# Moving the rotary multiply-adds of the retention heads from VectorE to GpSimd in a two-layer hybrid attention, retention and expert kernel

### What does this kernel compute?

```python
def rotary(x, pos):
    half = x.shape[-1] // 2
    inv = 1.0 / (R_ROPE_BASE ** jnp.linspace(0.0, 1.0, half, dtype=jnp.float32))
    ang = pos[:, None] * inv[None, :]
    cos, sin = jnp.cos(ang)[None, :, None, :], jnp.sin(ang)[None, :, None, :]
    x1, x2 = x[..., :half], x[..., half:]
    return jnp.concatenate([x1 * cos - x2 * sin, x1 * sin + x2 * cos], axis=-1)

def mixer_layer(x, ...):            # 512 tokens, D_MODEL 1024
    proj = rms_norm(x, norm_g) @ w_in
    aq, ak, av, rq, rk, rv, rg, gate_a, gate_b = jnp.split(proj, IN_SPLITS, axis=-1)
    ya = sliding_attention(aq, ak, av, ...) @ w_br_a      # 16 heads of 64, 2 KV heads, chunks of 64
    yb = retention(rq, rk, rv, rg) @ w_br_b               # 4 heads of 256; rotary on rq and rk
    merged = jax.nn.sigmoid(gate_a) * ya + jax.nn.sigmoid(gate_b) * yb
    return x + merged @ w_out

for l in range(2):                  # DEPTH
    x = mixer_layer(x, ...)
    x = hier_moe(x, ...)            # 32 SwiGLU experts of width 512, two of them per token
```

### Which lines change?

The six tensor_tensor operations of every pair of rq or rk tiles, each of 128x512 float32, are issued by GpSimd instead of VectorE: 16 pairs and 96 operations over both layers. The operands and the order within a pair stay the same, with a semaphore wait after each two. GpSimd begins a pair as soon as ScalarE has copied its second tile, where VectorE had it behind the softmax work of that tile. The wait until the zeros that GpSimd sends out of `rot` have landed now stands in GpSimd's own stream.

```diff
-        rot_link = sem("rot_link")
-        zeroed = sem("zeroed")
+        link_p = sem("link_p")
@@ gpsimd
-            pl.wait_ge(zero_out, 16 * (MAXBLK * BLK // P - 1))
-            pl.wait_ge(y_out, 16)
-            pl.sem_inc(zeroed, 1)
             with pl.Fori(0, DEPTH) as l:
                 def W(s, per, c):
                     pl.wait_ge(s, l * per + c)
+
+                pairs = 0
+                n_raw = 0
+                for n, (kind, i, _) in enumerate(PLAN):
+                    if kind in ("rq", "rk"):
+                        n_raw += 1
+                    if kind in ("rq", "rk") and i % 2 == 1:
+
+                        buf = rqv if kind == "rq" else rk
+                        j = i - 1 if kind == "rq" else (i - 1) % 4
+                        a, b = buf[:, j, :], buf[:, j + 1, :]
+                        if pairs == 0:
+                            pl.wait_ge(zero_out, 16 * (MAXBLK * BLK // P - 1))
+                            pl.wait_ge(y_out, 16)
+                        W(rraw, 16, n_raw)
+                        pl.tensor_tensor(rot[:, 0, :], b, C("sin"), ALU.mult).then_inc(link_p, 1)
+                        pl.tensor_tensor(rot[:, 1, :], a, C("sin"), ALU.mult).then_inc(link_p, 1)
+                        W(link_p, 48, 6 * pairs + 2)
+                        pl.tensor_tensor(a, a, C("cos"), ALU.mult).then_inc(link_p, 1)
+                        pl.tensor_tensor(b, b, C("cos"), ALU.mult).then_inc(link_p, 1)
+                        W(link_p, 48, 6 * pairs + 4)
+                        pl.tensor_tensor(a, a, rot[:, 0, :], ALU.subtract).then_inc(link_p, 1)
+                        pl.tensor_tensor(b, b, rot[:, 1, :], ALU.add).then_inc(link_p, 1)
+                        W(link_p, 48, 6 * pairs + 6)
+                        pairs += 1
+                        pl.sem_inc(rot_done, 1)
@@ vector
-                def rotate(kind, j, raw):
-                    W(rraw, 16, raw)
-                    buf = rqv if kind == "rq" else rk
-                    a, b = buf[:, j, :], buf[:, j + 1, :]
-                    dv.wait_ge(zeroed, 1)
-                    dv.tensor_tensor(rot[:, 0, :], b, C("sin"), ALU.mult).then_inc(rot_link, 1)
...
-                    dv.sem_inc(rot_done, 1)
-                turned = [0]
@@ vector, in the loop over the tiles
-                    if kind in ("rq", "rk") and i % 2 == 1:
-                        raw = [q for q in range(NTILE) if PLAN[q][0] in ("rq", "rk")].index(n) + 1
-                        rotate(kind, i - 1 if kind == "rq" else (i - 1) % 4, raw)
                     split_low(n, True)
```

### What did one profiled run look like?

One profiled execution on the slowest core, in us unless ns is written; L12 is line 12 of the kernel. 1 busy time (PEld: TensorE's weight loads), 2 busy tenths in 40 slices (PEclk: granted clock), 3 DMA queues, 4 the chain that ended last, 5 costly groups with the idle time before them and its releaser, 6 DMA issues.

```text
span 2297.4 us, 31761 instructions
## 1 busy us (share of the span) xinstructions
PE 2127.7 (93%) x10294; PEld 1229.0 (53%) x10295; DVE 894.5 (39%) x1840; ACT 698.1 (30%) x1189; POOL 110.7 (5%) x195
## 2 busy tenths in 40 slices
PE   6999999999799999999579999999997999999993
PEld 4777677788633333333257776777885333333331
DVE  4685475435511111111247754844454111111112
ACT  3446544232211111111234466431331111111110
POOL 3000000000000000000200000000000000000002
PEclk9999999999899999999879999999997999999997
DMA  8622122225479999999912221221352999999994
GB/s 282 260 74 74 37 74 74 74 98 199 156 308 425 422 421 425 422 421 425 333 51 74 74 74 53 80 90 62 122 195 111 401 424 420 426 422 421 423 424 182
DMA packets 121678, 547.44 MB, mean 238 GB/s; under 512 B 16288, under 2 KB 18528, under 8 KB 105040
## 3 DMA queue, kind: packets, MB, share of 16 engines
q1 hardware_dynamic: 107168, 497.06, 54.1%
q0 software_dynamic: 14176, 49.09, 5.9%
q10 hardware_dynamic: 240, 0.09, 0.0%
HBM read 511.87 MB, written 36.44 MB: 239 GB/s over the span
## 4 chain that ended last, share of the span: by engine, by line
PE 81%; DVE 9%; ACT 5%; issue 4%; DMA 1%; POOL 1%; DVEq 0%; ACTq 0%; POOLq 0%
PE bank L780 33%; PE bank L853 19%; PE bank L823 10%; PE bank L870 10%; PE bank L832 2%; ACT hT L1057 2%; PE bank L681 2%; DVE ring_r L1155 2%; PE bank L692 2%; DVE rr L1145 1%; PE bank L662 1%; DVE rr L1279 1%; PE bank L648 1%; PE bank L637 1%; DMA hT<-results_by_slot,dest 1%
## 5 line engine op out<-in xcount | busy, mean ns | idle before, releaser
L780 PE MATMUL bank<-hT_r,ring_r 128*128 128x512 f32 x1632 | 535.6, 402 | 13.9 <-DVE ring_r L1155 7.8
L780 PEld LDWEIGHTS bank<-hT_r,ring_r 128*128 128x128 f32 x1632 | 310.4, 190 | 96.2 <-DVE ring_r L1155 20.3
L780 PE MATMUL bank<-X_r,ring_r 128*128 128x512 f32 x816 | 321.2, 394 | 0.0
L1155 DVE TENSOR_TENSOR ring_r<-ring,ring_r 128x1024 fp32r<-128x1024 f32 x166 | 202.2, 1224 | 143.7 <-ACT ring_r L928 136.8
L823 PE MATMUL bank<-hn,PT 128*64 128x512 f32 x1056 | 242.2, 601 | 8.4 <-DVE PT L1356 8.4
L1381 DVE TENSOR_TENSOR hT<-hT,bank 128x256 f32<-128x256 f32 x64 | 27.0, 422 | 569.5 <-ACT hT L1066 569.5
L853 PE MATMUL bank<-ring,hT 128*64 128x512 f32 x1024 | 225.3, 593 | 1.9 <-DVE hT L1364 1.9
L853 PE MATMUL bank<-mix,hT 128*64 128x512 f32 x1024 | 225.2, 592 | 0.0
L928 ACT ACTIVATE ring_r<-ring 128x1024 fp32r<-128x1024 f32 x166 | 173.1, 1052 | 57.2 <-PE bank L780 35.0
L780 PEld LDWEIGHTS bank<-X_r,ring_r 128*128 128x128 f32 x816 | 155.6, 191 | 33.8 <-issue 3.4
L823 PEld LDWEIGHTS bank<-hn,PT 128*64 128x64 f32 x1056 | 77.3, 139 | 161.0 <-issue 161.0
(11 more groups left out here) (195 smaller groups left out, 2367.2 us busy)
## 6 DMA issues: line engine op xcount, KB each, us to landing
mix<-in_w_up SPq DMA_DIRECT2D x32, 2048.0 KB, 17.2
mix<-in_w_gate SPq DMA_DIRECT2D x32, 2048.0 KB, 12.6
ring<-in_w_up SPq DMA_DIRECT2D x32, 2048.0 KB, 16.8
ring<-in_w_gate SPq DMA_DIRECT2D x32, 2048.0 KB, 11.8
ring<-in_w_down SPq DMA_DIRECT2D x32, 2048.0 KB, 14.2
mix<-in_w_down SPq DMA_DIRECT2D x32, 2048.0 KB, 15.0
ring<-in_w_in SPq DMA_DIRECT2D x28, 2048.0 KB, 7.9
results_by_slot<-hT POOLq DMA_DIRECT2D x128, 128.0 KB, 6.3
```

The costliest lines, as they stand in the source:

```text
L780: ins = pe.matmul(ps[:, :], stationary, moving, start=first and j == 0, stop=last and j == 2)
L1155: dv.tensor_tensor(w_r, w, hi.bitcast(F32), ALU.subtract).then_inc(lo_done, 1)
```

### How fast was the old version?

| | before |
|---|---|
| median of 3 runs | 2299.7 us (2298.93 to 2300.86) |
| profiled execution, its own time | 2298.93 us |
| profiled execution, span | 2297.4 us |
| PE busy | 2127.7 us, 93% |
| PE weight loads busy | 1229.0 us, 53% |
| DVE busy | 894.5 us, 39% |
| ACT busy | 698.1 us, 30% |
| POOL busy | 110.7 us, 5% |
| mean granted TensorE clock | 0.97 of full speed |

### Faster or slower?

New time over old: 1.0277, so slower.

With the rotation on GpSimd the kernel takes 2362.53 us (median of 4 runs, 2358.6 to 2367.22), against 2299.31 us before: a ratio of 1.0277, 95% interval 1.0248 to 1.0308, some 63 us slower. The execution with the trace took 2366.36 us, 4 us above that median, so the spans of the two traces lie 67 us apart.

The account below looks back on a forecast made before the run. The prediction took TensorE to bound the mixer stages where the rotation runs. From 2299.7 us it subtracted 4 us saved and added 13 us of waits behind a longer softmax chain, about 2308 us, range 2294 to 2324 us.

Parts of the forecast that it names:

- TensorE bounds these stages and VectorE's rotation lay in idle time, so taking it away saves 4 us: Mixer stages with the rotation: 66 us leaves VectorE's idle time; TensorE's shorter waits for probabilities and low weights save 4 us.
- GpSimd's own speed matters little: Rotated pairs on GpSimd: a pair takes 3 to 9 us, and TensorE needs it only eight tiles later.
- The chain has 1.86 us of room, and four operations with two SBUF inputs lose 0.7 us each, so TensorE waits 0.8 us per pair, 13 us in all: Softmax chain beside GpSimd's rotation: exclusion on SBUF makes it 2.7 us longer, so TensorE waits 13 us over 16 pairs.
- the 2.7 us of the estimate: Softmax chain of a pair's second tile: predicted lengthening if four two-operand VectorE operations each wait about 0.7 us.
- the fourth operation of the list: Softmax chain: the one weight correction among four two-operand VectorE operations, each taken to wait about 0.7 us for GpSimd.
- Nothing else is added: Whole kernel: the sum was 2299.7 - 4 + 13, about 2308 us, with no further term.

### Why was the prediction wrong: the right mechanism, with the clock left out and the chain sized too short?

The time was forecast at 2308 us, in a range of 2294 to 2324, slower for the reason that GpSimd would get in the way of the softmax chain: the short VectorE operations that turn the logits of an attention unit into probabilities, which TensorE then takes. The kernel measured 2362.53 us. The direction and the kind of mechanism held; the size was off sevenfold, by some 9 us forecast against 63 us.

The main cause of the slowdown is the overlap of GpSimd's rotation with the softmax chain of VectorE. It lengthens the chain by some 4.6 us in 16 tiles, and TensorE stands waiting 37.8 us for the probabilities instead of 5.9 us. TensorE's granted clock fell after most of these waits, and over the kernel the lower clock costs another 35 us (mean granted clock 0.956 against 0.970). With the same 96 GpSimd operations held back until VectorE had finished a chain, the kernel took 2295.83 us beside 2300.45 us before. With the rotation kept on VectorE but put inside the chain, so that GpSimd did no arithmetic, it took 2358.54 us.

- *TensorE bounds these stages and VectorE's rotation lay in idle time, so taking it away saves 4 us.* Held. With the rotation left out on both engines the kernel was 0.25% faster (interval 0.15 to 0.35), 3 to 8 us, and the waits of 5.9 us for the probabilities were gone.
- *GpSimd's own speed matters little.* Held in so far as no engine waited for the rotated tiles, and its operations took 1.3 us each, inside the bounds of 0.48 to 1.43 us. It matters in another way: in the unit traced closely each VectorE operation that was held up lasted to the end of the GpSimd operation beside it, so that length is what it could lose.
- *The chain has 1.86 us of room, and four operations with two SBUF inputs lose 0.7 us each, so TensorE waits 0.8 us per pair, 13 us in all.* This step failed. In that unit the three tiny operations with two inputs lost 0.67, 0.97 and 1.09 us, 2.7 us together. That is the 2.7 us of the estimate, but by luck: the fourth operation of the list, the subtraction that corrects the weights of a coming tile, lost nothing, as it had started first and GpSimd's operation waited for it, and the other three lost more than 0.7 us on average. What the sum lacked is the normalisation at the end of the chain, a tensor_scalar, which was not in the list and lost 1.91 us. That makes 4.6 us instead of 2.7, and since the room comes off first, 1.9 us of error in the chain turned a wait of 0.8 us into one of 2.5. Over the 16 pairs TensorE waited 37.8 us where 13 us had been forecast.
- *Nothing else is added.* This step failed too: the sum had no term for the clock. The changed kernel's trace shows the full clock up to a wait of 2.47 us, a mean of 0.64 over the 4.8 us that follow, which is 0.36 x 4.8 = 1.7 us lost, and the full clock again. Fourteen of the 16 waits for the probabilities, of 1.8 to 3.2 us, have a lower clock behind them, and in the 10 us behind each of the 16 some 29 us were lost in all. Over the whole kernel it was 35 us more than before, more than the 31.9 us of added waits themselves. The kernel before gave only a weak sign of it: it had four such waits of 1.4 us, and the 10 us behind them had a mean clock of 0.83 once and 1.00 three times.

That the two engines shut each other out for whole instructions, and do not merely slow each other, is shown by the ends: VectorE's 128x2 operations, 0.16 us alone, ended 0.02 us after the GpSimd operations that ran beside them, three times in a row, and a GpSimd operation that started 0.02 us behind a weight correction of 1.21 us took 2.33 us, 1.0 us longer than usual. The Trainium skill, SBUF — State Buffer, under Who interferes with whom, states just this, and that whichever issues first makes the other wait; the trace agrees. It also states there that a VectorE instruction with two SBUF inputs contends with a GpSimd instruction that reads SBUF, not with one that only writes, and that tensor_scalar can contend through its 2-port mode. The run with GpSimd doing only memsets agrees: 256 of them beside the chains left the two-input operations at 0.16 us (at most 0.163), while the tensor_scalar took up to 1.170 us where it took at most 0.290 us before. The prediction used that rule for the two-input operations and left out its clause on tensor_scalar, which was the largest loss of any line in the chain.

That the clock follows TensorE's standing still, and not GpSimd's work, is shown from both sides. The kernel with the rotation inside VectorE's chain had no GpSimd arithmetic, and the clock fell after 13 of its 16 waits, which cost 23 us more than before. The kernel with GpSimd's operations in the gaps had all of the arithmetic, and a mean clock of 0.966 to 0.972 in its ten executions, as the kernel before had (0.967 to 0.970). What decides that two of the 16 waits had no lower clock behind them stays open.

The tensor_scalar's share was not measured by a run of its own. By the traces the normalisation took 30.0 us more than before over the whole kernel, of 72.9 us by which all of VectorE's work got longer; what the kernel would take without that share is not shown.

### What carries over to other kernels?

Before work goes to GpSimd, list the VectorE operations that will run beside it, with two SBUF inputs or a tensor_scalar on SBUF, and charge each up to the length of a whole GpSimd instruction, however small it is (here 0.7 to 1.1 us on operations of 0.16 us, beside GpSimd operations of 1.3 us); if they lie in a chain that TensorE waits for, place the GpSimd work in VectorE's gaps instead (here 2362.53 us beside the chain, 2295.83 us in the gaps). Where a kernel is bound by TensorE at full clock, a new wait can cost more than its length: here 32 us more of waits, in pieces of 1.8 to 3.2 us, came with 35 us more lost to the lower clock, and with the rotation inside VectorE's chain 34 us of waits came with 23 us. Pieces of 1.4 us were followed by a lower clock only once in four. Work that an engine does in idle time is worth little to move: 66 us of VectorE's time cost 3 to 8 us of the kernel's.

### What did the runs show of the hardware that I had not expected?

A GpSimd tensor_tensor of 1.3 us delays a VectorE operation of 128x2 elements from 0.16 to up to 1.25 us, eight times its length. A wait of TensorE of 2.5 us was followed by a stretch at the 1.2 GHz level in which the matmuls of 512 columns, pipelined, came about every 0.43 us where they had come every 0.23 us; 1.8 us per wait were lost so, on average over the 16 (29 us / 16). And a memset by GpSimd was harmless to two-input operations, none of which changed beside 256 of them, but not to a tensor_scalar, of which the worst took 1.170 us. A reciprocal and a tensor_reduce of the same chain, with one input each, kept their 0.17 and 0.42 us beside either kind of GpSimd work.
